# Weights interleaved or shifted by bytes, and streams reversed, in the products of a gated MLP

**Profile.** How to read it: one execution, slowest core, us unless ns; L and a number is a source line. 1 busy time by engine, 2 the same in 40 slices (tenths; PEclk the granted TensorE clock), 3 DMA queues, 4 the chain that set the end, 5 groups by cost and what they waited for, 6 DMA issues and landing times. The chain is left out here.

```text
span 3156.2 us, 52466 instructions
## 1 busy us (share of the span) xinstructions
PE 3059.6 (97%) x21178; PEld 2537.2 (80%) x21178; DVE 2152.3 (68%) x3320; ACT 1347.8 (43%) x2189; POOL 498.4 (16%) x650
## 2 busy tenths in 40 slices
PE   8999998899999999999999999999999999999998
PEld 6778776788888788868888888888888887888887
DVE  6777685767765677444445677777877777787786
ACT  6657656555545322023333333333433333444443
POOL 4334343766730011000000000000000000000000
PEclk9999999999999999999999999999999999999999
DMA  6466554212211544311111332333322344777773
GB/s 215 148 197 188 165 182 134 90 63 83 67 36 54 202 153 164 107 54 61 67 66 53 136 112 107 115 118 135 114 107 107 113 143 134 257 216 216 252 224 120
DMA packets 199948, 416.26 MB, mean 132 GB/s; under 512 B 15280, under 2 KB 99504, under 8 KB 193456
## 3 DMA queue, kind: packets, MB, share of 16 engines
q1 hardware_dynamic: 199728, 413.18, 39.6%
HBM read 295.66 MB, written 117.46 MB: 131 GB/s over the span
## 5 line engine op out<-in xcount | busy, mean ns | idle before, releaser
L3068 PE MATMUL ffn_ps<-ffn_t_p,ffn_w_p 128*128 128x512 f32 x2640 | 606.1, 389 | 0.0
L3068 PEld LDWEIGHTS ffn_ps<-ffn_t_p,ffn_w_p 128*128 128x128 f32 x2640 | 495.4, 188 | 103.3 <-DVE ffn_w_p L3243 0.6
L3083 PE MATMUL ffn_ps<-ffn_t_p_parts 128*128 128x512 f32 x1416 | 328.8, 391 | 7.3 <-DVE ffn_t_p_parts L3385 7.3
L3083 PEld LDWEIGHTS ffn_ps<-ffn_t_p_parts 128*128 128x128 f32 x1416 | 267.5, 189 | 63.9 <-DVE ffn_t_p_parts L3385 8.2
L430 POOL TENSOR_TENSOR w_low<-w_ring,w_high 128x1024 fp32r<-128x1024 f32 x84 | 215.6, 2569 | 312.2 <-ACT w_high L584 312.2
L3094 ACT ACTIVATE ffn_w_p<-ffn_w_p_sums 128x512 fp32r<-128x512 f32 x132 | 83.4, 632 | 336.3 <-DVE ffn_w_p_sums L3264 336.1
L546 PE MATMUL proj<-hn_high,w_high 128*128 128x512 f32 x544 | 222.0, 416 | 3.0 <-ACT hn_high L574 1.6
L546 PE MATMUL proj<-hn_high,w_low 128*128 128x512 f32 x544 | 208.6, 392 | 0.0
L546 PE MATMUL proj<-hn_low,w_high 128*128 128x512 f32 x544 | 207.4, 390 | 0.0
L3083 PE MATMUL ffn_ps<-ffn_t_p 128*128 128x512 f32 x696 | 162.5, 389 | 0.0
L3164 ACT ACTIVATE ffn_t_p_parts<-ffn_ring 128x1536 fp32r<-128x1536 f32 x59 | 87.8, 1487 | 158.4 <-PE ffn_ps L3083 147.7
(11 more groups left out here) (547 smaller groups left out, 6745.6 us busy)
## 6 DMA issues: line engine op xcount, KB each, us to landing
ffn_ring<-in_w_up SPq DMA_DIRECT2D x44, 1024.0 KB, 5.4
ffn_ring<-in_w_down SPq DMA_DIRECT2D x88, 512.0 KB, 5.4
w_ring<-in_w_feat SPq DMA_DIRECT2D x84, 512.0 KB, 4.0
ffn_ring<-scratch_values SPq DMA_DIRECT2D x88, 257.0 KB, 4.6
scratch_gates<-ffn_gate SPq DMA_DIRECT2D x44, 512.0 KB, 2.6
ffn_ring<-scratch_gates SPq DMA_DIRECT2D x88, 256.0 KB, 3.9
scan_in<-scratch_scan SPq DMA_DIRECT2D x16, 896.0 KB, 4.4
scratch_values<-ffn_raw SPq DMA_DIRECT2D x22, 513.0 KB, 3.5
```

The costliest lines, as they stand in the source:

```text
L3068: mm = pe.matmul(bank(name, s), w_part(name, a)[:, k * P:(k + 1) * P], t_part(name, b)[:, k * TB:(k + 1) * TB], start=k == a == b == 0, st ...
L3083: mm = pe.matmul(ps[:, DOWN_BANKS[2 * t + c]], down_part(n, x)[:, HID + t * TC:HID + (t + 1) * TC], down_part(n, y)[:, c * DH:(c + 1) * DH ...
```

**Timings so far.**

| | us |
|---|---|
| median of 2 runs | 3156.74 |
| span of the profiled execution | 3156.2 |
| TensorE busy (97% of the span) | 3059.6 |
| VectorE busy (68%) | 2152.3 |
| ScalarE busy (43%) | 1347.8 |
| matmuls of the up products (L3068), first to last start | 1791.2 to 2655.1 |

**Reference program.**

```python
def conv_ffn(hn, w_up, conv_w, conv_b, w_down):
    u = causal_dwconv(hn @ w_up, conv_w, conv_b)
    gate, val = jnp.split(u, 2, axis=-1)
    return (jax.nn.silu(gate) * val) @ w_down
...
        h = h + conv_ffn(rmsnorm(h, ffn_norm[l]), ffn_w_up[l], ffn_conv_w[l], ffn_conv_b[l], ffn_w_down[l])
```

**Modification.** In the up products the weight pieces of p4, p3, p1 and p7 hold the high and the low part in alternating elements, and no longer one after the other; the pieces of p1 and p7 start 32 elements (128 bytes) later in their buffers and that of p2 16 elements (64 bytes) later. The products p6, p3, p1, p7 and p2 stream their 512 columns in descending order and write them to PSUM in descending order. In the down product every third step, the one whose operands lie in the buffer of p6, does the same with w_down. p5 is as before. A pad after the weight pieces restores the alignment of the buffers behind them.

```diff
+        BESIDE = ("p4", "p3", "p1", "p7")
+        BACKWARD = ("p6", "p3", "p1", "p7", "p2")
+        W_SHIFT = {"p1": 32, "p7": 32, "p2": 16}
...
-        w_pieces = {name: F["w", name] if name == "p5" else both_kinds("ffn_w_" + name, [P, 2, PIECE]) for name in PRODUCTS}
+        w_pieces = {name: F["w", name] if name == "p5" else both_kinds("ffn_w_" + name, [P, W_SHIFT.get(name, 0) + 2 * PIECE])
+                    for name in PRODUCTS}
+        start_with(F["base"])
...
+        def w_half(name, kind, half):
+
+            if name == "p5":
+                return w_pieces[name][kind][:, half]
+            shift = W_SHIFT.get(name, 0)
+            both = w_pieces[name][kind][:, shift:shift + 2 * PIECE]
+            if name in BESIDE:
+                return both.rearrange("p (n a) -> p n a", a=2)[:, :, half]
+            return both[:, half * PIECE:(half + 1) * PIECE]
+
         def w_part(name, half):
-            return w_pieces[name][0][:, half]
+            return w_half(name, 0, half)
...
         def w_raw_sum(name):
-            return w_pieces[name][1][:, 1]
+            return w_half(name, 1, 1)
...
-                            mm = pe.matmul(bank(name, s), w_part(name, a)[:, k * P:(k + 1) * P],
-                                           t_part(name, b)[:, k * TB:(k + 1) * TB], start=k == a == b == 0,
+                            to, streamed = bank(name, s), t_part(name, b)[:, k * TB:(k + 1) * TB]
+                            if name in BACKWARD:
+                                to, streamed = to[:, ::-1], streamed[:, ::-1]
+                            mm = pe.matmul(to, w_part(name, a)[:, k * P:(k + 1) * P], streamed, start=k == a == b == 0,
                                            stop=k == HK - 1 and a == 1)
...
-                            mm = pe.matmul(ps[:, DOWN_BANKS[2 * t + c]], down_part(n, x)[:, HID + t * TC:HID + (t + 1) * TC],
-                                           down_part(n, y)[:, c * DH:(c + 1) * DH],
+                            to, streamed = ps[:, DOWN_BANKS[2 * t + c]], down_part(n, y)[:, c * DH:(c + 1) * DH]
+                            if n % 3 == 1:
+                                to, streamed = to[:, ::-1], streamed[:, ::-1]
+                            mm = pe.matmul(to, down_part(n, x)[:, HID + t * TC:HID + (t + 1) * TC], streamed,
                                            start=f == x == y == 0, stop=f == FF_T - 1 and x == 1)
```

**Forecast.** The prediction took TensorE's matmul start-to-start time as the bound in the up products. With unchanged work, a likeliest saving of some 6 us out of at most 51.5 us gave 3150 us, range 3108 to 3185 us.

**After the run.** New time over old: 1.0087, so slower.

The kernel with the change takes 3185.21 us (median of 2 runs, 3183.2 to 3187.2) against 3156.74 us: slower, by a ratio of 1.0087 [1.0057, 1.0116].

What follows compares the result with a forecast made beforehand.

Steps and rivals of the forecast that it cites:

- the other side: Touched matmuls: reads or reversed PSUM writes become dearer, 24 ns on 3864 matmuls, 3250 us; slower by over 2%: chance 0.11.
- that every product, whatever its addresses, stands at the same pace: Up products: p5 and p6 at 226.7 ns, the other five at 226.6, taken as speaking against collisions of reads.
- the gain: Touched up and down matmuls: likeliest saving some 6 us, small part of 51.5 us; faster by over 2%: chance 0.04.
- the 32 cycles: Each touched matmul: 544 cycles for 512 columns, 32 more than one a column; removing all would save 13.3 ns.
- The 24 ns: Projection: high by high pass takes 416 ns against 390 to 392 for the other two; applied to 3864 touched matmuls.
- TensorE bounds the stretch: Two windows of the up products: TensorE busy 417.45 of 420 us and 430.69 of 433 us at clock 1.00.
- The copies that write alternating elements had room: Beside the up products: VectorE busy 313 and 315 us, ScalarE 161, so somewhat dearer copies would fit.
- the time would stay within 2%: Whole kernel: time changes by no more than 2% either way, chance 0.85.
- the bound of 51.5 us: 3864 touched up and down matmuls: most that order and place of reads could save, 13.3 ns each, 1.6%.

**Why the prediction was wrong.**

Forecast was 3150 us with a range of 3108 to 3185, a small gain; measured were 3185.21 us, a loss of 28.5 us against 3156.74 us, 0.2 us past the upper end and to the other side.

**Main cause.** The change makes the matmuls of the MLP longer on an engine that has no idle time there. Reading the streamed operand in descending order takes a matmul from 226.7 to 233.3 ns from start to start, 6.6 ns or 16 cycles at 2.4 GHz, on 2640 matmuls of the up product and 696 of the down product, 3336 x 6.6 ns = 22.0 us. With the reversal alone the kernel took 3180.89 us, 22.8 us over the kernel before (3158.12 us beside it), most of the loss. With only the reads reversed it took 3181.97 us, with only the writes to PSUM reversed 3156.90 us, no difference: the read is what costs. The weights in alternating elements cost the same 6.6 ns in each of the four products that have them (alone 3170.45 us, 12.3 us over), and weights moved out of step with the stream by 128 or 320 bytes cost 6.3 to 6.5 ns (the shifts alone 3167.29 us, 9.5 us over 3157.80 us).

**They don't add.** Alone the three parts cost 0.71%, 0.42% and 0.28%, together 0.87% and not 1.41%. A product that is reversed and has alternating weights, as p3, stands at 233.5 ns, no higher than one with either. So in p3 taking back the reversal or the alternation alone would give nothing: either alone held it at 233.3 to 233.6 ns. One slower state with several ways into it fits this; that it is one mechanism in all three is argued and not shown. The means agree, but the patterns differ: with alternating weights alone every distance is 232 to 234 ns, with the weights of p2 shifted they go 236, 231 by turns.

**What failed: "that every product, whatever its addresses, stands at the same pace speaks for a cost of the weight change that no address moves".** Before the change all products did stand at 226.7 ns, but there every weight piece and every stream began at the same place of a 512-byte step; pads in the kernel saw to that, and its code showed it. Seven equal products were one test repeated, and said nothing about other places. With the weights of p1 128 bytes off its stream that product went to 233.0 ns; with weights and streams of p1, p7 and p2 all moved by 128 bytes they were back at 226.7 to 227.1 ns and the kernel at 3159.18 us (ratio 1.0009 [0.9999, 1.0019]). So 226.7 ns was a good alignment already reached, and no run found a faster one. The Trainium skill, "TensorE: Matmul & The Clock Gate", section "Step-by-step: what each phase is for", says that the stream and the weight load have independent read ports and that loading the next weights takes no read bandwidth from the running matmul. Here the place of one relative to the other moves the pace from 226.7 to 233 ns, so in this case the two are not free of each other; what they share no run shows.

**What failed with it: the gain.** The pace of 226.7 ns is 544 cycles for 512 columns. The forecast took a small part, some 6 us, of the 32 cycles by which 226.7 ns exceeds one column a cycle. No run here shows a matmul of 512 columns in these products at a steady pace below 226.7 ns, so these runs give no part of that bound back. In the trace before, the other stages with long runs of such matmuls (lines 546, 2174 and 2634) have a median distance of 227 ns as well.

**Right in kind, wrong in size: the other side.** The way to a slower kernel was named, reads or writes falling into a dearer state, but sized at 24 ns a matmul from the projection stage, which made 3250 us. It was 6.6 ns, and of reads and writes only the reads. The 24 ns were no dearer state either: they come from the mean of the high by high pass, 416 ns, and in the trace before its median is that of the other passes, 389 ns. Of its 544 matmuls 48 last 460 to 800 ns, like the one below behind a matmul of line 487, and without them its mean is 390 ns.
```profile
L546 PE MATMUL proj<-hn_high,w_high x544: 387/389/797, 15.4 to 515.2; 128*128 128x512 f32 x182
L546 PE MATMUL proj<-hn_low,w_high x544: 387/389/398, 23.0 to 515.4; 128*128 128x512 f32 x182
...
80.63 1.02 PE L487 MATMUL aux_v<-t_sq,cst 128*128 128x512 f32 x2
81.09 0.80 PE L546 MATMUL proj<-hn_high,w_high 128*128 128x512 f32 x1
```
The first two rows give the shortest, the median and the longest duration in ns. The range reached down by 49 us, nearly the whole bound of the gain, and up by only 28 us, which barely covers a full loss of 16 cycles: 3864 touched matmuls x 6.6 ns = 25.5 us, and (230.2 - 226.9) ns x 528 = 1.7 us more in p5.

**Right.** TensorE bounds the stretch: it was busy 420 of 420 us and 430.87 of 433 us after the change too, at a clock of 1.00. The copies that write alternating elements had room: those of ScalarE rose from 623 and 632 ns to 672 and 675 ns, and no wait of TensorE grew from it. That the time would stay within 2%, which had a chance of 0.85, came true, but on a sum with the wrong sign: the bound of 51.5 us held for the gain, and the loss was kept small by a cost of 6.6 ns that the forecast did not have.

**What stays open.** A reversed stream stood at 233.1 to 233.9 ns with its weights in eight different places, so either a descending read is dearer by itself or it is never in step with a load; a load of the weights in the opposite order, which would tell these apart, was not tried. Why alternating weights, whose load takes 193 ns and not 188, cost 6.6 ns of pace is not settled either. Weights 256 bytes off their stream came back to the fast pace, so the step that has to agree may be 256 bytes as well as 512.

**What to carry to other kernels.**

When a full TensorE runs at one even pace, look at what that evenness has in common (here the alignment of all operands) before taking it for a limit of the engine, and price a change of the operands' layout by start-to-start distances, product by product. Keep the stationary operand contiguous and begin it at the same place of a 512-byte step as the streamed one, which held 226.7 ns in every product here; stream forward, and reverse on the PSUM side if an order has to be reversed. Undo all parts of such a change together: here each part alone was enough for the slower pace.

**What the runs showed of the hardware that was not expected.**

- The place of the weights relative to the stream is worth up to 6.5 ns of 226.7: at 0 the fast pace, at 128 and 320 bytes 233.0 and 233.2 ns, and at 256 bytes the fast pace again after seven matmuls.
- A disturbed pace outlives its cause. Behind a reversed product the next forward matmuls took 239 and 231 ns (medians) before 227 (p4 and p5 with the reversal alone); behind the shifted p2 it was six matmuls of 228 to 236 ns. With the whole change p2 is both reversed and shifted, and p5, which the change leaves alone, needs nine matmuls to come back: that is how it went from 226.9 to 230.2 ns.
- A stream that descends only by blocks of 64 bytes costs as much as one that descends element by element (233.3 ns both), and a descending write to PSUM nothing (226.7 ns).
- Weights at a step of two fp32 elements cost 6.6 ns a matmul. The Trainium skill, "SBUF — State Buffer", section "Door 1: The DMA port swizzle (why `[64,N]` ≈ `[32,N]`)", lets one stride by up to four fp32 elements for free, as long as a 16-byte line is hit twice or more; for weight loads beside a stream the trace does not agree.
